# Two router products fewer on TensorE, and the expert counts by a diagonal on VectorE

## The diff under test

The product with ones is left out for the first tile, whose running sum is zero. The product that gave the counts as a column is left out; VectorE instead multiplies the first 32 rows of the counts along the free axis by the identity and sums each row.

```diff
+        count_d = rs.take(E_N, parts=E_N)
...
-            link(dve.tensor_copy(over_v[0:E_N, 3:4], bank[6][0:E_N, E_N:E_N + 1]))
+            link(dve.tensor_tensor(count_d, count_b[0:E_N], ident[0:E_N, 0:E_N], ALU.mult))
+            link(dve.tensor_reduce(over_v[0:E_N, 3:4], count_d, AX_X, ALU.add))
             dve.tensor_copy(over_vi, over_v).then_inc(over_done, 1)
...
-                    pe.matmul(bank[7][:, 0:E_N], before, picked[:, t, :], start=True, stop=False)
-                    pe.matmul(bank[7][:, 0:E_N], ones, running[:, t, :], start=False, stop=True)
+                    pe.matmul(bank[7][:, 0:E_N], before, picked[:, t, :], start=True, stop=(t == 0))
+                    if t >= 1:
+                        pe.matmul(bank[7][:, 0:E_N], ones, running[:, t, :], start=False, stop=True)
                     pe.transpose(bank[7][0:E_N, P:2 * P], gmat[:, t, :], ident).then_inc(pos_ready, 1)
-            pe.matmul(bank[6][:, 0:E_N], ones, running[:, NTOK, :], start=True, stop=True)
-            pe.matmul(bank[6][0:E_N, E_N:E_N + 1], running[:, NTOK, :], ones[:, 0:1], start=True, stop=True).then_inc(counts_ready, 1)
+            pe.matmul(bank[6][:, 0:E_N], ones, running[:, NTOK, :], start=True, stop=True).then_inc(counts_ready, 1)
```

## The program it belongs to

```python
logits = (h @ router_w + router_b).astype(jnp.float32)
top_vals, top_idx = lax.top_k(logits, TOP_K)
gates = jax.nn.softmax(top_vals, axis=-1)
e_flat = top_idx.reshape(-1)
...
order = jnp.argsort(e_flat)
e_s, tok_s, g_s = e_flat[order], tok_flat[order], g_flat[order]
counts = jnp.bincount(e_flat, length=N_EXPERTS)
padded = ((counts + MOE_BLOCK - 1) // MOE_BLOCK) * MOE_BLOCK
start = jnp.cumsum(counts) - counts
block_end = jnp.cumsum(padded)
pstart = block_end - padded
dest = pstart[e_s] + (jnp.arange(n_assign) - start[e_s])
...
def expert_block(args):
    tok, e = args
    xb = h[tok]
    up = xb @ w_up[e] + b_up[e]
    act = clamped_swiglu(up[:, :D_FF], up[:, D_FF:])
    return act @ w_down[e] + b_down[e]
```

## Where the time went without the edit

| what | value |
|---|---|
| median of 3 runs | 2879.74 us (2868.67 to 2887.11) |
| profiled execution, its own time | 2878.74 us |
| span of its profile | 2876.8 us |
| TensorE busy (matmul) | 2693.4 us, 94% of the span |
| VectorE busy | 1355.5 us, 47% |
| ScalarE busy | 879.1 us, 31% |
| mean granted clock of TensorE | 0.957 |
| chain that ended last | TensorE 92%, VectorE 3%, issue 2% |
| the up products' line, L1306, of that chain | 35% |

### Profiler output for the unedited kernel

The page is one execution under the profiler, slowest core; times in us unless marked ns, Lnnn a source line. Parts: engine busy times, 40 slices in busy tenths (PEclk is TensorE's granted clock), DMA queues, the critical chain, the costliest instruction groups (busy, mean ns, idle before and its releaser), DMA issues.

```text
span 2876.8 us, 43871 instructions
## 1 busy us (share of the span) xinstructions
PE 2693.4 (94%) x16083; PEld 2314.4 (80%) x16084; DVE 1355.5 (47%) x2698; ACT 879.1 (31%) x1345; POOL 468.0 (16%) x519
## 2 busy tenths in 40 slices
PE   6998869999999999989999999999998999998994
PEld 4665547777778887959999999999998999997993
DVE  3133313333356663444665466564645565664444
ACT  2101022322345551312342333332323233432223
POOL 1455410000000000231111111211111111111100
PEclk9999979989989999969999999999999999999997
DMA  5301110000001113067898898997887889987853
GB/s 149 89 23 30 30 37 1 15 15 2 12 30 45 44 59 118 30 250 246 281 346 285 267 336 306 312 339 233 289 273 248 306 301 309 353 300 237 266 175 126
DMA packets 246057, 511.48 MB, mean 178 GB/s; under 512 B 31505, under 2 KB 63761, under 8 KB 245970
## 3 DMA queue, kind: packets, MB, share of 16 engines
q1 hardware_dynamic: 203664, 445.23, 43.7%
q0 software_dynamic: 22400, 51.29, 7.2%
q10 hardware_dynamic: 19906, 13.72, 1.8%
HBM read 475.92 MB, written 42.63 MB: 180 GB/s over the span
## 4 chain that ended last, share of the span: by engine, by line
PE 92%; DVE 3%; issue 2%; ACT 1%; DMA 1%; ACTq 1%; SPq 0%; DVEq 0%; POOL 0%; POOLq 0%
PE bank L1306 35%; PE bank L1940 5%; PE bank L1336 4%; PE bank L1337 4%; PE bank L1338 4%; PE bank L1221 4%; PE bank L1845 4%; PE bank L1988 3%; PE bank L1990 3%; PE bank L1989 3%; PE bank L1929 3%; PE bank L1809 3%; PE bank L1863 2%; PE bank L1962 2%; PE bank L1328 2%
## 5 line engine op out<-in xcount | busy, mean ns | idle before, releaser
L1306 PEld LDWEIGHTS bank<-arena,ring 128*128 128x128 f32 x4096 | 514.3, 192 | 14.3 <-issue 12.0
L1306 PE MATMUL bank<-arena,ring 128*128 128x128 f32 (+2 forms) x4096 | 516.1, 288 | 10.3 <-issue 10.3
L1306 PE MATMUL bank<-arena 128*128 128x128 f32 (+2 forms) x4096 | 512.8, 287 | 0.0
L1306 PEld LDWEIGHTS bank<-arena 128*128 128x128 f32 x4096 | 509.7, 191 | 0.0
L1118 DVE TENSOR_SCALAR arena<-bank,arena 128x192 f32<-128x192 f32 x512 | 189.4, 411 | 360.5 <-PE bank L1306 359.5
L1104 DVE TENSOR_TENSOR lo_arena<-arena,w_hi 128x2048 fp32r<-128x2048 f32 x128 | 292.0, 2281 | 0.0
L945 ACT ACTIVATE w_hi<-arena 128x2048 fp32r<-128x2048 f32 x128 | 242.6, 1895 | 0.0
L1336 PE MATMUL bank<-w_hi,act_hl 128*128 128x512 f32 x512 | 205.4, 401 | 22.2 <-issue 22.2
L1337 PE MATMUL bank<-w_hi,act_hl 128*128 128x512 f32 x512 | 202.3, 395 | 0.0
L1338 PE MATMUL bank<-lo_arena,act_hl 128*128 128x512 f32 x512 | 200.9, 392 | 0.0
L955 ACT ACTIVATE act_hl<-arena 128x384 fp32r<-128x384 f32 x128 | 67.0, 524 | 417.1 <-DVE arena L1133 417.1
(11 more groups left out here) (338 smaller groups left out, 4076.0 us busy)
## 6 DMA issues: line engine op xcount, KB each, us to landing
ring<-in_w_up_dram SPq DMA_DIRECT2D x128, 1024.0 KB, 7.3
arena<-in_w_up_dram SPq DMA_DIRECT2D x128, 1024.0 KB, 6.7
arena<-in_w_down_dram SPq DMA_DIRECT2D x128, 1024.0 KB, 5.9
ring<-in_w_in_dram SPq DMA_DIRECT2D x15, 1024.0 KB, 5.5
arena<-in_x_dram SPq DMA_DIRECT2D x16, 512.0 KB, 8.9
ring<-in_w_ssm_glu_dram SPq DMA_DIRECT2D x8, 512.0 KB, 4.4
ring<-in_w_attn_o_dram SPq DMA_DIRECT2D x4, 1024.0 KB, 5.2
ring<-in_w_out_dram SPq DMA_DIRECT2D x4, 1024.0 KB, 5.2
```

What stands on the lines that cost most here:

```text
L1306: ins = pe.matmul(bank[u % 4][:, a * PASS:a * PASS + rows], up_chunk(2 * m + k // 4)[:, k % 4, f:f + P], x_T[:, k, 0:rows], start=(k == 0) ...
```

## A guess before measuring

The prediction took TensorE to bound the kernel around the change. Two removed products gave 0.5 us on the path, VectorE's instruction nothing: about half a microsecond off 2879.74 us, yet it named 2877 us, range 2845 to 2910.

## On the chip

The edit saved 0.81% of the run time.

The changed kernel took 2845.14 us (median of 6 runs, 2843.35 to 2851.83), the kernel before 2873.82 us (6 runs, 2865.56 to 2887.11). The ratio is 0.9919 with a 95% interval of 0.9890 to 0.9947: some 0.8% faster, about 29 us by the medians. The profiled execution took 2844.09 us, with a span of 2842.2 us against 2876.8, so the two traces differ by 34.6 us. The ratios here compare runs within 1.5% of the fastest of their kernel, so where stalls scatter a kernel's runs, the ratio shows the low side of the effect.

A forecast was written before the change was run, and what follows sets the result against it.

The forecast's parts named there:

- TensorE bounds the kernel around the change: Between the router's last tile and first expert pass, TensorE goes from counts straight to 27.67 us of bias products, then transposes.
- The two products: Counts' column product (0.27 us) and first tile's product with ones (about 0.61 us): at most 0.9 us saved, 0.5 on path.
- VectorE's extra instruction: One short instruction lengthens the count table's way; some 17 us of slack before TensorE needs the table swallow it.
- The stalls of some 16 us: Expert loop: waits for instructions; moving its code eight instructions may remove them or bring more; without both, about 2846 us.
- the middle: Whole kernel: about half a microsecond less than 2879.74 us; 2877 us predicted, chance of within 1% 0.70.
- The strongest way to the other side: Expert loop: shifted code misses its instructions in five or more further passes at 16 us each, giving about 2960 us.

The follow-up runs named there:

- run 31: Not a follow-up run: the words belong to "run 31 times", the number of trips of the 1805-instruction expert loop; no time of its own.
- changed, 240 on (16 back): The changed kernel with 240 idle instructions (480 satisfied waits) at the start of TensorE's program, 16 nearer the program's start by packets of 256: 2991.36 us, ratio 1.0440.
- changed, 128 on, 1282 long: The changed kernel with 128 idle instructions in front and the up product's 160-row version removed, those passes using the one for 192: 2921.31 us, ratio 1.0203.

## Afterwards

### Why the prediction was right, and where its middle was off

The main cause of the 29 us is the place of the expert loop's code in TensorE's program, and not the time of the two products that were taken away. The loop is 1805 TensorE instructions long, run 31 times. In the profiled execution of the kernel before two of its passes took 56.6 and 57.9 us where the changed kernel takes 41.3 us, and with each of the two came nine 16 KB packets on the instruction queue; the changed kernel has none in the loop from 1340 to 2740 us. These two passes are 31.9 us of the 34.6 us between the two traces. The proof is in two runs. With all of the change in place, but the loop moved back by 8 idle instructions at the start of the program, the kernel took 2902.7 us (2880.5 to 2939.4) and had four such passes; the kernel before took 2865.1 us beside it. With none of the change, but the loop moved by 248 idle instructions to the place that the change gives it within a packet, it took 2852.2 us (2841.0 to 2858.0) beside the same 2865.1 us, had no such pass, and ran from the second pass to the last in 1402.9 us against 1402.6 us of the changed kernel. By the medians of that occasion the place alone gave 12.9 us. The kernel before scatters from one execution to the next with its stalls, and whether that is all of the difference to 29 us is not shown.

Point by point:

- TensorE bounds the kernel around the change: right. From the last router tile's products to the bias products it is idle for only 0.33 us in either trace, and the bias products take 27.67 us in both.
- The two products are worth at most 0.9 us, 0.5 us of it on the path: right in size. The two traces show that the stretch that lost the counts' product is 0.33 us shorter, 2.35 us against 2.68. What the first tile's product gave is too small to be told from the two traces.
- VectorE's extra instruction disappears in the slack of the count table's load: right. The two instructions that took the place of one copy (0.15 us) took 0.18 and 0.17 us, and the table's load was issued 19.6 us before TensorE went on (the prediction called it some 17 us, and its own two times are 19.7 us apart); that TensorE waited there for a VectorE copy of the biases is the same in both.
- The stalls of some 16 us are waits for instructions, and moving the loop by eight instructions may remove both, for about 2846 us: this is what came about, though it had been given only a small chance. In the profiled executions the two passes got 15.3 and 16.6 us shorter, and the median is 2845.1 us. The mechanism was a reading before, and the runs and the packets bear it out now.
- The step that failed is the middle. The prediction left the stalls as they were and took half a microsecond off 2879.74 us. That gives 2879.2 us and not the 2877 us that it names; for the other 2 us it gives no reason. And it put the time without stalls at the edge of the range, which began at 2845. That the measured 2845.14 us lies inside is luck of 0.14 us. It lies within 1% of the kernel before by the median of six runs, 2873.82 us; against the 2879.74 us of three runs, from which the prediction started, it would be 1.2% less. The prediction treated the place as chance. The place is no chance: 6 runs out of 6 of the changed kernel lie between 2843 and 2852 us, and a shift back by 8 instructions brings the stalls back. The direction could not be had from the rows of the kernel before. Of four other places that were tried for this loop within a packet of 256 instructions, only the one that the change gives, 8 instructions nearer to the start of the program, was faster; 16 and 120 farther from the start and 24 nearer to it were slower, so luck was against the change.
- The strongest way to the other side, five or more further passes that miss their instructions, for 2960 us: the mechanism was right and the size far too small. With 24 idle instructions more than the changed kernel has, the time was 3281 us, with 128 more 3305 us: the loop was loaded again on nearly all of its 31 trips. Against the kernel before, a change of this kind has some 430 us to lose and 30 to win.

The Trainium skill, in "Runtime: NRT & Kernel Launch", section "Instruction fetch mechanics", says that TensorE's instruction memory is 128 KiB, or 2048 instructions, refilled in 16 KiB blocks of 256. The packets of 16 KB here agree. As an estimate from those figures, a loop of 1805 instructions is seven blocks and 13 instructions, so at any place it touches at least eight blocks, which is all that the memory holds, with none to spare for a block fetched ahead behind the loop's end. The runs agree in that 1282 instructions caused no reload at a place where 1805 did on nearly every trip. The same section says that a taken branch whose target is outside a window of two pages forces a fetch. For TensorE this is not what the traces show: the changed kernel's loop jumps over versions of the up product, each some 525 instructions or two packets long, and back over all 1805, and had no instruction packet from 1340 to 2740 us. The measurement decides.

Where the loop's first and last instruction lie, counted in packets of 256 from the start of the built TensorE program:

| kernel | loop from | to | instruction packets from 1340 us on | median, us |
|---|---|---|---|---|
| changed | 32.94 | 39.98 | 0 | 2845.1 |
| before | 32.97 | 40.02 | 18 | 2873.8 |
| changed, 8 on | 32.97 | 40.02 | 36 | 2902.7 |
| changed, 24 on | 33.03 | 40.08 | 241 | 3281.1 |
| changed, 240 on (16 back) | 33.88 | 40.92 | 85 | 2991.4 |
| before, 248 on | 33.94 | 40.98 | 0 | 2852.2 |
| changed, 128 on | 33.44 | 40.48 | 259 | 3304.6 |
| changed, 128 on, 1282 long | 33.44 | 38.44 | 0 | 2921.3 |

(The packets are counted up to 2740 us, in the runs with 24 and 128 to 3100 us.) The table counts from the built program; whether something stands ahead of it on the chip is not seen, so the boundaries may lie some instructions off. The number of packets that the loop touches does not decide by itself: by this count the changed kernel and the one with 24 idle instructions more both touch eight, and only the second reloads, on nearly every trip. It stays open why the place of the kernel before reloads only in one pass or a few, among passes with the same branches and the same code, why the changed kernel moved back to that place stalls more often, and why the time differs between executions (2841 to 2890 us over all runs of the kernel before). The traces narrow it down: in the kernel before and in the changed kernel with its loop 8 on, all six stalled passes are narrow ones (up products for 128 rows) right behind a wide one (for 160), and in each case the first of the nine packets starts while the wide pass still runs, ahead of any stall. A block fetched ahead just before the loop jumps back, which then takes the room of one that the loop still needs, would do that, but no run isolated it.

### What to carry to other kernels

Count the instructions of the longest hardware loop of each engine. Here 1282 TensorE instructions ran without a reload at the place where 1805 had one on nearly each trip, so keep a hardware loop well below 1805 rather than tune its place. When idle time of the kind "issue" stands ahead of products that have all their data, look at the instruction queue in the same window; nine packets and 16 us came together here. In a kernel whose loop is that long, every edit ahead of it can move the time by many times its own worth, so time an edit of one microsecond with the loop's place held fixed.

### What was not expected of the hardware

- Eight idle instructions in front, executed while TensorE had nothing to do, cost some 57 us by the medians (2845.1 to 2902.7 us, on different occasions), and 24 of them 436 us. Nine packets came with 17.5 us of span in the run with 8 idle instructions, 16.0 us with 24, 14.9 us with 128 and 14.2 us with 240, so the price of a reload is near 16 us, but not the same everywhere.
- The stall is not one wait. In the pass from 2143.87 us it is 2.27 us at the top and 11.1 us ahead of the down product (L1336), the first work behind the jumps over the other two versions of the up product and over the products for rows above 128. That it waits for the code behind those jumps is a reading; no run isolated them.
- The stalls came with a lower clock too: the window of 56.5 us with one stall had a granted clock of 0.91, and the changed kernel with 24 idle instructions in front, where nearly each trip stalls, a mean of 0.912 over its whole span, against 0.960 of the changed kernel.
